# A feed-forward down projection as seven block products a chunk, over sums of hidden blocks and of weight blocks

## The edit

Each chunk's down projection is cut into 2x2 blocks: hidden [tokens x channels] in blocks A of 256x512, weights in blocks B of 512x512. Seven products of sums of such blocks take the place of eight block products. The sums of the hidden blocks (`hb`: HB0 to HB6, high and low parts each) are made by VectorE and ScalarE after each `up` unit, and those of the weights (`tw`: T1 to T4, each 128x2048, in place in the `raw` buffers) by VectorE. A chunk has seven weight units of 24 matmuls (`dp`), each of which is split as any other. The products come out in token order, and VectorE adds them to `R`, which is turned to token order ahead of the first of them (`rt`); nothing is turned behind the last. Each chunk's down projection now comes right behind its own up projection, and there is a fourth `raw` buffer in the stage. The loads are the same 16 units of down weights, cut in other shapes.

```diff
+SUMS = (("B11", 0), ("T1", 0), ("B21", 3), ("T2", 0), ("B22", 1), ("T3", 2), ("T4", 3))
...
     def down(c):
-        if c == 3:
-            for r in (3072, 3584):
-                for o in (0, 512):
-                    full("down", 4, 512, lambda I, r=r, o=o: _slab(I["w_down"][0][r:r + 512], ar(o, o + 512)))
-            return
-        for m in range(4):
-            full("down", 8, 256,
-                 lambda I, r=1024 * c, o=256 * m: _slab(I["w_down"][0][r:r + 1024], ar(o, o + 256)))
-
-    up(0)
+        for r, o in ((0, 0), (512, 512), (0, 512), (512, 0)):
+            full("down", 4, 512, lambda I, r=1024 * c + r, o=o: _slab(I["w_down"][0][r:r + 512], ar(o, o + 512)))
...
+        def hidden_blocks(c, u_):
+            if u_ > 1:
+                return {"a_up": 5, "d_hid": 8}, []
+            return {"a_up": 2, "d_hid": 3}, [("open", ("s3", c, u_), "tmp"), ("close", ("s3", c, u_), [("d_hid", 0)])]
...
         def release():
             while held:
-                emit("split", held.pop(0))
+                u = held.pop(0)
+                if sum_of[u] == "T1":
+                    emit("tw", u)
+                emit("split", u)
+                if sum_of[u] in ("B21", "B22", "T3"):
+                    emit("tw", u + 1)
...
                 yield
+            if key == "up":
+                emit("hb", *meta)
             unit_done(hold=hold)
...
-        def ff_down(c, n=4):
-            for u_ in range(n):
-                yield from project("down", 2, 8, (c, u_))
+        def ff_down(c):
+            for i in range(7):
+                u = at[0]
+                assert u == down_unit(c, i)
+                info[u] = ("down", 4, 2, "sum", (c, i))
+                for t in range(2):
+                    emit("dp", c, i, t)
+                    yield
+                unit_done(hold=c == 3 and i == 6)
 
         token_turn(2, half_in(("up", "up"), ((0, 0), (0, 1))), 8)
-        run(ff_up(0, 2))
-        for c in range(4):
...
+            def dp(c, i, t):
+                u = down_unit(c, i)
+                ts_ = slice(128 * t, 128 * t + 128)
+                if i in (2, 4):
+                    o_ = slot(*down_bank(c, i, t))
+                    e.wait_ge(*on("d_res", "dp", c, {2: 0, 4: 1}[i], t, i=1))
+                else:
+                    o_ = taken(e, *down_bank(c, i, t))
+                h, l = weights(u, 4)
+                high, low_ = HB[i]
+                high_no, low_no = ((1, 2), (2, 3), (1, 4), (3, 6), (4, 7), (2, 3), (5, 8))[i]
+
+                def ready(lo, k):
+                    step = ("hb", c, k // 2 if i in (0, 5) else 2 + k // 2)
+                    e.wait_ge(*(on("d_hid", *step, i=low_no) if lo else on("a_up", *step, i=high_no)))
+
+                e.wait_ge(*on("a_hi", "split", u))
+                for k in range(4):
+                    ready(0, k)
+                    mm(o_[:, :], high[:, k, ts_], h[:, k, :], k == 0 and i not in (2, 4), False)
+                for k in range(4):
+                    ready(1, k)
+                    mm(o_[:, :], low_[:, k, ts_], h[:, k, :], False, False)
+                for k in range(4):
+                    e.wait_ge(*on(low[u], "split", u, i=k + 1))
+                    m_ = mm(o_[:, :], high[:, k, ts_], l[:, k, :], False, k == 3)
+                m_.then_inc(S("p_pj"), 1)
...
+            def rt(j):
+                for i in range(4):
+                    o_ = taken(e, "rt", j, i)
+                    tb, c = 2 * j + i // 2, i % 2
+                    for q in range(4):
+                        e.wait_ge(*on("a_al", "al", 2, j, i=4 * c + q + 1))
+                        t = tr(o_[:, 128 * q:128 * q + 128], R[:, 4 * c + q, 128 * tb:128 * tb + 128])
+                    t.then_inc(S("p_tp"), 1)
...
             def split(u):
                 n = units[u][1] // hi_pieces(u)
-                if u:
-                    e.wait_ge(S(f"s_raw{u % NRAW}"), 16 * (u // NRAW + 1))
+                if sum_of[u] in ("T1", "T2", "T3", "T4"):
+                    e.wait_ge(*on("d_tw", "tw", u))
...
+                e.wait_ge(*on("d_hid", *last_part(u, 1, 1 if info[u][3] == "in" else None)))
+                if u_ < 2:
+                    high(0, HA[:, ks, first_half])
+                    made(1)
+                    high(5, slot("s3", c, u_).rearrange("p (k n) -> p k n", k=2))
+                else:
+                    high(2, HX[:, :, first_half])
+                    made(1)
+                    high(1, HA[:, ks, second_half])
+                    made(2)
+                    high(3, HA[:, ks, first_half])
+                    made(5)
+                    high(4, HX[:, :, first_half])
+                    high(6, HX[:, :, second_half])
...
+                u = up_unit(c, u_)
+                e.wait_ge(*on("d_hid", *last_part(u, 1, 1 if info[u][3] == "in" else None)))
+                if u_ < 2:
+                    s3 = taken(e, "s3", c, u_).rearrange("p (k n) -> p k n", k=2)
+                    tt(s3, a1, a2, ALU.subtract).then_inc(S("d_hid"), 1)
+                    low_part(0, a1, 1)
+                    own(1)
+                    low_part(5, s3, 2)
+                    return
+                tt(a2, a2, x2, ALU.add).then_inc(S("d_hid"), 1)
+                own(1)
+                tt(a1, a2, a1, ALU.subtract).then_inc(S("d_hid"), 1)
+                low_part(1, a2, 2)
+                low_part(2, x1, 1)
+                own(4)
+                tt(x1, x1, a1, ALU.subtract).then_inc(S("d_hid"), 1)
+                low_part(3, a1, 3)
+                own(5)
+                low_part(4, x1, 4)
+                low_part(6, x2, 5)
...
+            def tw(u):
+                b = u - ("B11", "T1", "B21", "T2", "B22", "T3", "T4").index(sum_of[u])
+                b11, b22, b12, b21 = (raws[home[source[b] + i]][:, :] for i in range(4))
+
+                def split_of(v):
+                    e.wait_ge(*on("a_hi", "split", v))
+                    e.wait_ge(*on(low[v], "split", v))
+
+                def operand(i):
+                    e.wait_ge(*loaded(source[b] + i))
+
+                def formed(v):
+                    e.wait_ge(*on("d_tw", "tw", v))
+
+                name = sum_of[u]
+                if name == "T1":
+                    split_of(b)
+                    operand(0)
+                    operand(2)
+                    t = tt(b11, b12, b11, ALU.subtract)
+                elif name == "T2":
+                    split_of(b + 1)
+                    operand(1)
+                    formed(b + 1)
+                    t = tt(b11, b22, b11, ALU.subtract)
+                elif name == "T3":
+                    formed(b + 1)
+                    t = tt(b12, b22, b12, ALU.subtract)
+                else:
+                    split_of(b + 2)
+                    formed(b + 3)
+                    t = tt(b21, b21, b11, ALU.subtract)
+                t.then_inc(S("d_tw"), 1)
...
+            def dp(c, i, t):
+                step = ("dp", c, i, t)
+                ps = slot(*down_bank(c, i, t))[:, :]
+                U, V = R[:, 4 + t, :], R[:, 6 + t, :]
+                c11, c12, c21, c22 = total(t, 0), total(t, 1), total(2 + t, 0), total(2 + t, 1)
+
+                def add(n, o_, a):
+                    e.wait_ge(S("d_res"), order.base[step, "d_res"] + n)
+                    tt(o_, a, o_, ALU.add).then_inc(S("d_res"), 1)
+
+                e.wait_ge(*on("p_pj", *step))
+                if c == 0 and i in (0, 5):
+                    cp(V if i else U, ps).then_inc(S("d_res"), 1)
+                elif i == 0:
+                    add(0, U, ps)
+                elif i == 1:
+                    add(0, c22, ps)
+                elif i == 2:
+                    add(0, c11, ps)
+                elif i == 3:
+                    add(0, U, ps)
+                    if c == 3:
+                        add(1, c12, U)
+                        add(2, V, U)
+                        add(3, c21, V)
+                        add(4, c22, V)
+                elif i == 4:
+                    add(0, c12, ps)
+                elif i == 5 and c < 3:
+                    add(0, V, ps)
+                elif i == 5:
+                    add(0, c22, ps)
+                    add(1, c21, ps)
+                else:
+                    add(0, c21, ps)
+
             def rope(dst, ps, step, u):
                 e.wait_ge(*on("p_pj", *step))
```

More of the change, by code:

```diff
@@ L281, in sb @@
             return nc.alloc_sbuf_tensor_at(name, shape, dt, offset=off)
-        raw = [sb(f"raw{i}", [128, UNIT]) for i in range(NRAW)]
+        raws = [sb(f"raw{i}", [128, UNIT]) for i in range(NRAW)]
         whi = [sb(f"whi{i}", [128, UNIT], F32R) for i in range(NSPL)]
@@ L359, in program @@
         top[0] = kv_at
-        B2H = sb("B2H", [128, 8, T], F32R)
-        B2L = sb("B2L", [128, 8, T], F32R)
+        HB = [[sb(f"HB{i}{w}", [128, 4, 256], F32R, at=b_at + 8192 * i + 4096 * j if i < 4 else None) for j, w in enumerate("HL")]
+              for i in range(7)]
+        HA = sb("HA", [128, 4, T])
```

(166 more changed lines are left out.)

117 lines of the change are left out of this document (68 added, 49 removed).

## What the kernel has to compute

```python
f = jnp.square(jax.nn.relu(x @ w_up[l] + b_up[l])) @ w_down[l] + b_down[l]
x = layer_norm(DN_ALPHA * x + f, ln3_g[l], ln3_b[l])
```

## Where the time went without the edit

| | before |
|---|---|
| median of 3 runs | 1723.11 us (1722.65 to 1725.8) |
| the profiled execution | 1722.29 us, span 1720.5 us |
| TensorE matmul busy | 1684.5 us, 98% of the span |
| VectorE busy | 861.5 us, 50% |
| ScalarE busy | 766.8 us, 45% |
| GpSimd busy | 747.2 us, 43% |
| chain that ended last | 89% TensorE, 5% VectorE, 3% ScalarE |
| granted TensorE clock, mean | 0.995 |

### One profiled run, no edit

How to read it: one execution, slowest core, us unless ns; L and a number is a source line. 1 busy time by engine, 2 the same in 40 slices (tenths; PEclk the granted TensorE clock), 3 DMA queues, 4 the chain that set the end, 5 groups by cost and what they waited for, 6 DMA issues and landing times.

```text
span 1720.5 us, 23473 instructions
## 1 busy us (share of the span) xinstructions
PE 1684.5 (98%) x9064; PEld 1362.2 (79%) x9064; DVE 861.5 (50%) x1769; ACT 766.8 (45%) x1311; POOL 747.2 (43%) x1001
## 2 busy tenths in 40 slices
PE   8999899999999999999999999999999999999998
PEld 7977567977988888887877777877788777787876
DVE  6498774534631212125656666166454554545445
ACT  6564752632642323224454445155445553534434
POOL 5554413422455555552455555555441333324430
PEclk9999999999999999999999999999999999999999
DMA  7422001211232232322212221211221311212201
GB/s 297 174 93 104 25 2 49 98 50 50 91 106 98 92 105 76 108 77 71 92 56 74 74 74 56 92 68 55 92 70 51 98 54 54 67 58 80 72 27 57
DMA packets 24807, 137.03 MB, mean 80 GB/s; under 512 B 2511, under 2 KB 5839, under 8 KB 11000
## 3 DMA queue, kind: packets, MB, share of 16 engines
q1 hardware_dynamic: 24696, 135.53, 23.2%
HBM read 133.40 MB, written 2.12 MB: 79 GB/s over the span
## 4 chain that ended last, share of the span: by engine, by line
PE 89%; DVE 5%; ACT 3%; DMA 1%; issue 1%; DVEq 0%; ACTq 0%; SPq 0%
PE ps L1451 86%; PE ps L1455 3%; DMA raw<-wall 1%; PE ps L1459 1%; ACT whi L1957 1%; DVE tmp L2402 0%; DVE XL L2477 0%; ACT XH L1957 0%; DVE XL L2473 0%; ACT L1957 0%; DVE ESG L2399 0%; DVE LG L2402 0%; DVE LNS L2433 0%; DVE mb L2405 0%; ACT tmp L1957 0%
## 5 line engine op out<-in xcount | busy, mean ns | idle before, releaser
L2911 POOL TENSOR_TENSOR wlo<-raw,whi 128x256 fp32r<-128x256 f32 (+1 forms) x916 | 671.3, 769 | 795.9 <-ACT whi L1957 795.8
L1957 ACT ACTIVATE whi<-raw 128x2048 fp32r<-128x2048 f32 (+4 forms) x135 | 231.5, 1718 | 193.8 <-PE ps L1451 185.1
L1451 PE MATMUL ps<-XH,whi 128*128 128x512 f32 (+1 forms) x1176 | 298.9, 375 | 4.0 <-ACT XH L1957 3.8
L1451 PE MATMUL ps<-XL,whi 128*128 128x512 f32 (+1 forms) x1176 | 281.8, 361 | 0.1
L1451 PE MATMUL ps<-XH,wlo 128*128 128x512 f32 (+1 forms) x1176 | 281.3, 361 | 0.0
L1451 PEld LDWEIGHTS ps<-XH,whi 128*128 128x128 f32 x1176 | 201.5, 190 | 43.3 <-ACT XH L1957 6.3
L1451 PEld LDWEIGHTS ps<-XL,whi 128*128 128x128 f32 x1176 | 205.3, 189 | 35.0 <-DVE XL L2477 0.3
L1451 PEld LDWEIGHTS ps<-XH,wlo 128*128 128x128 f32 x1176 | 205.4, 190 | 34.2
L2504 DVE TENSOR_TENSOR R<-ps,R 128x512 f32<-128x512 f32 (+1 forms) x112 | 73.0, 652 | 258.6 <-PE ps L1451 257.9
L1451 PE MATMUL ps<-BH,whi 128*128 128x512 f32 (+1 forms) x448 | 123.6, 395 | 0.0
L1451 PE MATMUL ps<-BL,whi 128*128 128x512 f32 (+1 forms) x448 | 118.3, 383 | 0.8 <-DVE BL L2838 0.8
(11 more groups left out here) (318 smaller groups left out, 2695.8 us busy)
## 6 DMA issues: line engine op xcount, KB each, us to landing
raw<-wall SPq DMA_DIRECT2D x107, 1024.0 KB, 4.8
raw<-wall SPq DMA_DIRECT2D x11, 512.0 KB, 3.5
raw<-wall SPq DMA_DIRECT2D x8, 576.0 KB, 3.6
raw<-wall SPq DMA_DIRECT2D x4, 768.0 KB, 4.1
BFL<-scr SPq DMA_DIRECT2D x2, 1024.0 KB, 7.0
outN<-Y SPq DMA_DIRECT2D x8, 256.0 KB, 2.1
MEM<-memT SPq DMA_DIRECT2D x2, 512.0 KB, 5.0
XTA<-x SPq DMA_DIRECT2D x2, 512.0 KB, 9.6
```

The lines of the kernel that those rows point to most:

```text
L1451: return nc.tensor.matmul(o_, l, r_, start=start, stop=stop, skip_group_check=True)
L1957: return nc.scalar.activation(o_, i_, func, bias=bias, scale=scale)
L2911: t = tt(wlo[u % NSPL][:, c], raw[u % NRAW][:, c], f32(whi[u % NSPL][:, c]), ALU.subtract)
```

## Expected

The prediction took GpSimd's low parts, late at each down phase's entry and slower than the matmuls they feed, as the bound. It summed 1723 - 22 + 28 + 1 = 1730 and predicted 1729 us, range 1710 to 1744.

## Timing with the edit

Change in run time: +1.5%.

| | before | after |
|---|---|---|
| median | 1723.96 us (4 runs, 1722.65 to 1725.8) | 1747.49 us (4 runs, 1745.45 to 1757.92) |
| ratio, 95% interval | | 1.0148, 1.0106 to 1.019 |
| span of the profiled execution | 1720.5 us | 1746.6 us |
| TensorE matmuls | 9064, busy 1684.5 us | 8968, busy 1681.5 us |

The kernel became 1.5% slower. The 96 matmuls are gone, and yet TensorE is busy for almost as long. In part that is the clock: its mean over the profiled execution fell from 0.995 of full speed to 0.987. The rest of it isn't assigned.

What follows compares the result with a forecast made beforehand.

Steps and rivals of the forecast that it cites:

- the first mechanism: Down phase: each unit feeds TensorE 5.5 us but its low part costs GpSimd 6.1 to 6.5 us, making GpSimd the slower.
- The gain, 22 us: Down projection: 24 of 192 matmuls leave each of four chunks, 96 in all, worth 22 us.
- The loss of a down phase, 7 us forecast: Each chunk's down phase: last product ends at 45 us against 38 us of matmuls; 7 us lost, 28 in all.
- VectorE's new work could slow GpSimd: Beside GpSimd's operations: more VectorE work could slow them further; no size given.
- VectorE's hidden sums, priced at 0.7 to 0.9 us: Down-phase entry: T1 waits for a square and eight operations after the third up unit, at 0.7 to 0.9 us.
- The last chunk, 8 us forecast with the layer norm: Behind the last chunk: additions and layer norm may add 1 to 2 us, beside the 7 us lost per chunk.
- the transposes only move: TensorE's transposes: the change moves them only; no time was given for them.
- The other side, 1709 us: Down-phase entry: splitting T1 and B21 earlier, or faster sums, leaves little but 2 us a chunk lost; faster 0.30.
- GpSimd's lead of three units: Down phase: three buffers let GpSimd start only three units ahead; on the other side this covers its deficit.
- The other condition for 1709 us: Down-phase entry: sums running at nearer 0.6 us would let GpSimd's lead cover its deficit, ending at about 1709 us.

## Review

### Why the prediction was wrong

The direction and the first mechanism were right: a forecast of 1729 us, slower, because seven units a chunk of 5.4 us of matmuls each, whose low parts cost GpSimd more than that and start late, lose more than 96 matmuls give back. The size was not: 1747.49 us measured, 24 us slower in place of 5.

**The main cause.** TensorE waits in the down phases for GpSimd's low parts and VectorE's additions, because GpSimd's seven low parts and VectorE's new sums meet at the entry of each phase and one holds up the other. Halving GpSimd's operations in the down units, with every VectorE operation kept, took the kernel from 1747.49 to 1711.87 us, below the 1723 of before. Cutting VectorE's weight sums to 16 columns instead gave 1734.7 us, its hidden work in three chunks 1734.39 us. It takes both kinds of work to lose the full 10 us a cycle: cycles of 92.5 us fell to 87.4 without the weight sums, 87.1 without the hidden work, 83.5 without either, and 83.3 with half the low parts. How much of it is the slowing of each operation and how much only its amount no run separates as a whole; the single durations below show the slowing.

**The gain, 22 us: right.** 96 matmuls left. With half the low parts the cycle was 83.3 us where 360 matmuls make 82 and the 384 of before make 87 to 88.

**The loss of a down phase, 7 us forecast, about 10 measured: the mis-sized term.** The forecast followed GpSimd through the phase: the low part of the third unit (B21) from 10 us on, five low parts of 6.4 us each to 42 us, the last product 3 us later, at 45. In chunk 2 that was the path, and only its times were longer: B21's low part began at 11.7 us, five low parts took 33.3 us, to 45.0, and the last product ended 3.2 us later, at 48.2. The step that failed is the price of the work of VectorE and GpSimd side by side. The forecast had said that VectorE's new work could slow GpSimd and gave it no microsecond, and it had no term for GpSimd slowing VectorE. The runs showed three costs in its place:

- VectorE's hidden sums, priced at 0.7 to 0.9 us, took 1.1 to 1.2 us beside T1's low part, and that took 8.76 us. Six of them, from the second square on to the last one that ScalarE's high parts, and behind them its split of B21, wait for, took 7.0 us (671.97 to 678.94); the same six, an up unit earlier with GpSimd idle, took 4.1 us (660.34 to 664.47). Less that difference, B21's low part would have begun at about 9 us, as forecast (an estimate from these rows).
- B21's low part took 8.95 us, because two of its operations lasted until weight sums of VectorE were over. With the weight sums cut to 16 columns it took 5.6 us.
- B22's low part took 7.67 us, by one more such sum. The other three took 5.6 us each, less than the 6.4 forecast. In chunk 1 that sum stood for 12.2 us instead, T4's low part began only 41.5 us into the phase, and the cycle was the longest, 93.8 us.

The price of the sums came from a mean of 0.886 us in the trace before, and that mean hid the effect. The same line took 0.69 us when GpSimd was idle and 1.17 us beside a low part (timeline of VectorE before):

```profile
667.75 0.69 DVE L2510 TENSOR_TENSOR tmp<-tmp 128x512 f32<-128x512 f32 x1 [3.60 <-ACT B2H L1957]
...
673.19 1.17 DVE L2510 TENSOR_TENSOR tmp<-tmp 128x512 f32<-128x512 f32 x1 [4.03 <-ACT B2H L1957]
```

Two losses more had no term at all: 1.3 us a phase (1.8 in chunk 0) in which the third product waits for an addition behind VectorE's sums, and the clock. After waits of 2.9 and 0.9 us the granted clock was 0.66 over the next 5 us, matmuls started 0.43 us apart in place of 0.227, and 12 of them took 1.6 us longer (2.4 us in chunk 0). In chunk 2 each stood ahead of a later wait for a low part (2.9 and 0.3 us), so they added little to its length. The Trainium skill, in TensorE: Matmul & The Clock Gate, Part 1: The HAM clock gate, has two levels for this clock gate, 1.2 and 2.4 GHz, and the trace agrees: the granted clock was 0.50 from 693 to 695 us and 1.00 ahead of the wait, at 0.425 and 0.227 us a matmul of 512 columns.

**The last chunk, 8 us forecast with the layer norm, 13 measured.** Its down phase with the norm took 59.3 us (761.98 to 821.3), against 54.6 us before (742.32 to 796.87) with 24 matmuls more; less 5.4 us for those, that is 10.2 us over. The phase before also held the transposes of `R`, eight groups at 0.36 us, 2.9 us in all, which now run in the first up phase: 13 us over. The low parts of B22 and T3 took 9.4 and 7.4 us here, beside VectorE's last additions and the norm.

**The sum.** The first three cycles are 32 us over their matmuls and the last phase 13, which makes the 45 us lost in the stage (23.4 us longer, and 22 saved). In the forecast's terms, 1724 - 22 + 32 + 13 = 1747. That the transposes only move was right: they take 3.5 us where they are now.

**The other side, 1709 us if T1 and B21 are split before the down phase: wrong in its reason.** The reason was that GpSimd's lead of three units would cover its deficit. With T1's low part begun 5.0 us ahead of the phase and B21's 3.5 us into it, by reordering alone, the kernel took 1745.44 us. GpSimd started 5.5 us earlier against the phase and ran at 8.3 to 9.0 us a unit beside VectorE, and the third product waited 3.6 us for an addition behind VectorE's slowed queue. An idle stretch of an engine ahead of its late work looked like the loss; it was not what set the time. The other condition for 1709 us, hidden sums at nearer 0.6 us, was tested only by more than that: with them over 8 of 256 columns in three chunks the kernel took 1734.39 us.

### What to carry to other kernels

When a change trades matmuls for elementwise work, lay out the new work of VectorE and GpSimd in the stretch where it falls and price each at what it takes beside the other (here 1.1 to 1.2 in place of 0.7 us, 7.7 to 9.0 in place of 5.6 us), not alone and not by busy share. A mean over many instructions can mix the two, so look at single ones, with the other engine idle and busy. A reordering is no cure where two engines share what they wait for; take work off one of them. And smaller units need all that feeds them, every split of weights too, to shrink with the matmuls: here a unit's low part stayed at 5.6 us or more while its matmuls went from 10.9 to 5.4.

### What the runs showed of the hardware

VectorE operations on two SBUF inputs sometimes stood until GpSimd's whole series without a gap was over. In the run with both kinds of VectorE work cut, an operation on 16 columns, which takes 0.17 us elsewhere, took 11.93 us. Its VectorE timeline, then GpSimd's:

```profile
668.07 11.93 DVE L2792 TENSOR_TENSOR raw<-raw,raw 128x16 f32<-128x16 f32 x1
```

```profile
663.19 16.78 POOL L3190 TENSOR_TENSOR wlo<-raw,whi 128x256 fp32r<-128x256 f32 x24 [4.27 <-ACT whi L2100]
682.03 18.16 POOL L3190 TENSOR_TENSOR wlo<-raw,whi 128x256 fp32r<-128x256 f32 x26 [2.06 <-ACT whi L2100]
```

GpSimd's 24 operations end at 679.97 us and VectorE's at 680.00. In the changed kernel itself (VectorE, then GpSimd) a sum that takes 2.3 us took 12.2: GpSimd's series ends at 613.83 us, the sum 2.15 us later.

```profile
603.78 12.20 DVE L2795 TENSOR_TENSOR raw<-raw,raw 128x2048 f32<-128x2048 f32 x1
```

```profile
593.04 20.79 POOL L3189 TENSOR_TENSOR wlo<-raw,whi 128x256 fp32r<-128x256 f32 x27
```

The Trainium skill, in SBUF — State Buffer, Who interferes with whom, says that a VectorE instruction with two SBUF inputs contends with a GpSimd instruction that reads SBUF. The trace agrees, at 0.69 against 1.1 to 1.2 us an operation, and VectorE's additions from PSUM kept 0.69 us beside the same GpSimd series. The same page, under its heading on SBUF's two separate sides, says that the loser is blocked for the other's whole instruction. For GpSimd the trace agrees: its operations of 0.73 us took 2.06 and 2.76 us and ended just behind VectorE's sums of 2.28 and 2.63 us. For VectorE it was more: the 11.93 us lasted over some 17 of GpSimd's instructions of 0.7 us, so here the measurement goes beyond the page. Why the same pair takes turns in one chunk and stands for 10 us in the next is left open.
